# 512 window columns instead of 516, attention heads in pairs, the last pairs' attention after the keys and values

## The chip, the cores and the metric

The kernel runs on all 8 cores of one Trainium2 chip. Every core runs the same program on its own share of the tokens; no core talks to another. The metric is the device time of the slowest core in microseconds (us), as the median of several runs. Engines are named as in the profile: PE is TensorE's matmul, PEld its weight load, DVE is VectorE, ACT is ScalarE, POOL is GpSimd, SP is SyncE, whose queue issues the weight loads.

## The reference

One inference step of a two-layer decoder, for a prompt of 512 tokens and 8 samples of one token each, all in fp32 with width 1024:

```python
for i in range(2):
    x = x + 0.5 * swiglu(rmsnorm(x), ffn1_wg[i], ffn1_wu[i], ffn1_wd[i])
    h = rmsnorm(x)
    if i == 0:   # stick-breaking attention, 16 heads of 64
        q, k = rmsnorm per head of h @ wq, h @ wk;  v = h @ wv
        z = q.k / 8 + bias_h                       # masked to s < t
        a = sigmoid(z) * prod over s < j < t of (1 - sigmoid(z_j))
        x = x + (a @ v) @ attn_w_o
    else:        # causal conformer convolution, 31 taps
        x = x + conv_module(h, ...)
    x = x + 0.5 * swiglu(rmsnorm(x), ffn2_wg[i], ffn2_wu[i], ffn2_wd[i])
    x = x + sigmoid(rmsnorm(x) @ ple_w_gate[i]) * (p[i] @ ple_w_proj[i])
```

The prompt attends to itself. A sample attends to 512 past tokens, which lie in four pages of 128 tokens in a paged cache of keys and values; a page table says which. Keys, values and the last inputs of the convolution are outputs too.

## The kernel before, in words

**Share of a core.** A core owns 64 prompt tokens and one sample. Because the convolution looks back 30 tokens, it computes QN = 94 prompt tokens from the attention on, and keys and values need all tokens before them. So it has a *window* of the last 512 prompt tokens up to its own, and behind them its sample and three columns of zeros: T = 516 columns. `A` = 96 columns (94 prompt tokens, the sample, a zero) are *active* after the keys and values.

**Precision.** An fp32 product is made of three fp32r matmuls: high part times high part, low times high, high times low. ScalarE makes the high part of each weight unit (L909, a unit is 128 x 2048 numbers, 1 MB), VectorE the low part (L1282). Three split buffers exist. Raw units arrive in four buffers `w_raw`, and from unit `MORE_FROM` on in four more, `w_more`, which lie over the window's normed activations `h_hi` and `h_lo` and so can be filled only when the last key or value unit has been used. SP issues the loads in order of units and waits for each buffer.

**Stages.** (1) First feed-forward block over the window, weights stationary: `window_tile` (L514) makes for each 128 x 128 weight tile six matmuls, three products of two halves of 258 columns, as one PSUM bank holds 512 fp32 columns. An output takes two banks; there are three such slots. 22 hidden tiles of two outputs with 8 weight tiles each, then 8 outputs of 22 tiles. (2) Queries, four units with active columns stationary and 512 columns of weights moving (`active_unit`, L588). (3) Eight units of keys and values in 16 tiles, each cut into two *halves* of 24 matmuls, with the attention between them. (4) Output projection, feed-forward block, embedding gate, the second layer: all with active columns stationary, each unit 12 matmuls of 512 columns.

**Order of stage 3.** `KV` lists the tiles, `STEPS` says what follows after which half (L128 to L157), and all engines walk the same list, each doing its own part in its own queue:

- `half` t: half a tile on PE; after an odd one DVE evacuates the tile (L1456) and for a key ACT squares it.
- `sums` m, `keys` m: sum of squares over a head by a matmul (L626), logarithm and exponential on ACT (with a load of its function table on either side), product on DVE (L1385).
- `value_t` m: the value tile turned on PE (L653) and copied by ACT.
- `scores` h: PE makes a head's logits (L666) and adds the mask (L667) into one of two banks; ACT makes both sigmoids (L1019, L1023); DVE runs the product along the row as a scan (L1397) and multiplies (L1403).
- `turned` h: the weights turned by PE (L677), copied by ACT (L1030). `out` h: times values (L687); every second head ACT and DVE take the pair's high and low part (L1034, L1407).
- `spread`: the sample's query is spread over all partitions (L641, L1390). `page` g: POOL gathers a page of keys and multiplies it with the query (L1752), DVE reduces it over a head (L1412). Two buffers exist, and a gather waits for the reduction of the page before it. `softplus`, `later`: the sample's products along its tokens, then ACT's exponential gives `aw`. POOL then multiplies four pages of values (L1766) and adds them (L1769), seven instructions; `sample` sums over the partitions with 16 one-column matmuls (L704).
- `hi`, `lo`: one weight unit split by ACT and by DVE.

The heads run just behind their keys: the score of the last head stands after half 29, and after the last half only the last four outputs are left. PE's slots for key, value and sum tiles are two pairs of banks, so a new tile waits until the one before the last has been evacuated (`slot_free`).

## Time and profile before

| | |
|---|---|
| median of 3 runs | 995.48 us (994.59 to 996.32) |
| the profiled execution | 994.66 us, slowest core's span 993.1 us |
| PE busy | 939.0 us, 95% of the span |
| PEld busy | 786.8 us, 79% |
| DVE busy | 641.3 us, 65% |
| ACT busy | 480.9 us, 48% |
| POOL busy | 100.3 us, 10% |
| chain that ended last | PE 74%, DVE 11%, DMA 5%, issue 5%, ACT 4% |

The page gives one execution on the slowest core. Busy shares are means over stages with different limits, so the stage windows and the chain of waits say more than they do. The chain follows the last instruction back to what released each step. Durations of matmuls in the timeline overlap, since they are pipelined; what one costs in a row of many is read from the length of a piece of the chain, divided by its count.

### The profile page before, as it was taken

The numbers are of one execution on the slowest core, as the hardware profiler recorded it, in microseconds if no ns is written. First come the engines' busy times: TensorE is split into PE (matmuls) and PEld (weight loads), VectorE is DVE, ScalarE is ACT, GpSimd is POOL, SyncE is SP. The second block draws the span as 40 slices with busy tenths as digits, with TensorE's granted clock in tenths as the row PEclk, the third lists the DMA queues.
The fourth block names the chain that finished last, engine by engine and source line by source line (L and its number), as shares of the span: only waits on it lengthen the run. The fifth ranks groups of instructions, "written<-read, shape, count | busy, mean of one in ns | idle before, by whom it ended". The sixth has DMA issues, their size and how long they took to land.

```text
span 993.1 us, 15606 instructions; the slowest of 8 cores (985.9 to 993.1 us)
## 1 busy us (share of the span) xinstructions
PE 939.0 (95%) x6022; PEld 786.8 (79%) x6022; DVE 641.3 (65%) x526; ACT 480.9 (48%) x490; POOL 100.3 (10%) x64
## 2 busy tenths in 40 slices
PE   3999999999999999999999889999899989699997
PEld 3999999999999999798877676777567655466774
DVE  6644423444323446756655558989988887888996
ACT  3422211322212233543656247777787675567775
POOL 5000000000000004404205201000000006000000
PEclk9999999999999999999989799999999999799999
DMA  8422222222322222541231179999999999299993
GB/s 264 181 85 90 110 99 86 86 85 86 121 92 86 86 86 86 175 165 69 74 124 44 51 236 327 344 346 329 342 345 328 344 344 347 41 315 340 346 337 117
DMA packets 28967, 187.67 MB, mean 189 GB/s; under 512 B 4592, under 2 KB 4912, under 8 KB 7264
## 3 DMA queue, kind: packets, MB, share of 16 engines
q1 hardware_dynamic: 24992, 178.99, 52.8%
q0 software_dynamic: 1408, 4.89, 1.7%
q10 hardware_dynamic: 2496, 2.81, 1.0%
q8 instruction: 49, 0.80, 0.3%
q14 instruction: 22, 0.18, 0.1%
HBM read 185.50 MB, written 1.18 MB: 188 GB/s over the span
## 4 chain that ended last, share of the span: by engine, by line
PE 74%; DVE 11%; DMA 5%; issue 5%; ACT 4%; ACTq 0%; DVEq 0%; SPq 0%
PE ps L514 45%; PE ps L588 22%; DVE w_lo L1282 5%; DMA w_raw<-weights 4%; PE ps L666 2%; PE ps L599 2%; ACT w_hi L909 2%; DMA x<-xt 1%; DVE sg_m L1397 1%; PE ps L687 1%; DVE y_raw L1639 1%; PE ps L626 1%; PE ps L677 1%; PE ps L780 0%; DVE stats L1293 0%
## 5 line engine op out<-in xcount | busy, mean ns | idle before, releaser
L1282 DVE TENSOR_TENSOR w_lo<-w_raw,w_hi 128x2048 fp32r<-128x2048 f32 x107 | 244.3, 2292 | 58.4 <-ACT w_hi L909 57.7
L909 ACT ACTIVATE w_hi<-w_raw 128x2048 fp32r<-128x2048 f32 x107 | 204.0, 1910 | 105.9 <-PE ps L514 74.2
L514 PE MATMUL ps<-h_hi,w_hi 128*128 128x258 f32 x960 | 199.3, 289 | 17.4 <-DVE h_lo L1288 15.5
L514 PE MATMUL ps<-h_lo,w_hi 128*128 128x258 f32 x960 | 195.8, 286 | 0.0
L514 PE MATMUL ps<-h_hi,w_lo 128*128 128x258 f32 x960 | 195.1, 285 | 0.0
L514 PEld LDWEIGHTS ps<-h_hi,w_hi 128*128 128x128 f32 x960 | 151.0, 192 | 21.1 <-issue 20.7
L514 PEld LDWEIGHTS ps<-h_lo,w_hi 128*128 128x128 f32 x960 | 151.7, 192 | 0.0
L514 PEld LDWEIGHTS ps<-h_hi,w_lo 128*128 128x128 f32 x960 | 150.8, 192 | 0.0
L1282 DVE TENSOR_TENSOR w_lo<-w_more,w_hi 128x2048 fp32r<-128x2048 f32 x57 | 129.7, 2288 | 16.8 <-ACT w_hi L909 16.1
L588 PE MATMUL ps<-w_hi,n_hi 128*96 128x512 f32 x312 | 124.6, 399 | 9.7 <-DVE n_lo L1514 5.6
L588 PE MATMUL ps<-w_hi,n_lo 128*96 128x512 f32 x312 | 123.0, 394 | 0.0
L909 ACT ACTIVATE w_hi<-w_more 128x2048 fp32r<-128x2048 f32 x57 | 108.9, 1913 | 27.9 <-PE ps L588 21.1
L588 PE MATMUL ps<-w_lo,n_hi 128*96 128x512 f32 x312 | 122.1, 391 | 0.0
L588 PEld LDWEIGHTS ps<-w_hi,n_hi 128*96 128x96 f32 x312 | 50.2, 161 | 35.3 <-issue 16.0
L1336 DVE TENSOR_TENSOR ur<-ps,r_bc 128x516 f32<-128x516 f32 x22 | 15.3, 695 | 91.9 <-PE ps L514 91.9
L514 PE MATMUL ps<-a_lo,w_hi 128*128 128x258 f32 x352 | 71.1, 283 | 0.0
L514 PE MATMUL ps<-a_hi,w_hi 128*128 128x258 f32 x352 | 71.1, 283 | 0.0
L514 PE MATMUL ps<-a_hi,w_lo 128*128 128x258 f32 x352 | 71.0, 283 | 0.0
L969 ACT ACTIVATE a_hi<-prod 128x516 fp32r<-128x516 f32 x22 | 14.0, 636 | 113.0 <-DVE prod L1341 113.0
L588 PEld LDWEIGHTS ps<-w_lo,n_hi 128*96 128x96 f32 x312 | 50.7, 162 | 22.0
L588 PEld LDWEIGHTS ps<-w_hi,n_lo 128*96 128x96 f32 x312 | 50.2, 161 | 19.0
L514 PEld LDWEIGHTS ps<-a_lo,w_hi 128*128 128x128 f32 x352 | 54.8, 190 | 0.0
(210 smaller groups left out, 1147.2 us busy)
## 6 DMA issues: line engine op xcount, KB each, us to landing
w_raw<-weights SPq DMA_DIRECT2D x109, 1024.0 KB, 11.7
w_more<-weights SPq DMA_DIRECT2D x60, 1024.0 KB, 15.9
...
```

The lines of the kernel that those rows point to most:

```text
L514: ins = pe.matmul(ps[:, s + b, 0:HALF], wt[:, pair_slot(u), w], mv[:, k, b * HALF:(b + 1) * HALF], start=first and n == 0, stop=last and n ...
L588: ins = pe.matmul(out, st[:, k, :], wt[:, pair_slot(u), w0:w0 + width], start=first and n == 0, stop=last and n == 2)
L599: ins = pe.matmul(ps[0:A, bank, 0:width], full[:, k, :], raw(u)[:, w0:w0 + width], start=first, stop=last)
L626: ins = pe.matmul(ps[:, banks_of(o) + b, 0:HALF], head_ones, prod[:, m % 2, b * HALF:(b + 1) * HALF], start=True, stop=True)
L666: pe.matmul(ps[0:QN, 4 + h % 2, :], q_t[r, hp, 0:QN], k_t[r, hp, 0:SEQ], start=True, stop=False)
L677: ins = pe.transpose(ps[:, 6, c * QN:(c + 1) * QN], sg_p[0:QN, h % 3, c * P:(c + 1) * P], ident[0:QN, 0:QN])
L687: ins = pe.matmul(ps[r, 7, 0:QN], v_tok[:, c, h * HD:(h + 1) * HD], a_t[:, h % 2, c, :], start=c == 0, stop=c == PG - 1)
L909: act.activation(w_hi[:, n % SPLIT, :], raw(u), ACT.Copy).then_inc(split_hi, 1)
L969: act.activation(a_hi[:, f, :], prod[:, q % 2, :], ACT.Copy).then_inc(a_hi_ok, 1)
L1282: dve.tensor_tensor(w_lo[:, n % SPLIT, :], raw(SPLITS[n]), w_hi[:, n % SPLIT, :].bitcast(F32), ALU.subtract).then_inc(split_lo, 1)
L1336: dve.tensor_tensor(halves(ur[:, :]), slot(o + 1), halves(r_bc[:, :]), ALU.mult).then_inc(evac, 1)
L1397: dve.tensor_tensor_scan(row, row, zero_row, 1.0, ALU.mult, ALU.max).then_inc(scan_ok, 1)
```

## The change

The window becomes 512 columns, and a core has two sample places, NS = 2. On cores 0 to 6 the sample's columns stand in the first two columns of the window, which hold no prompt token that the core needs (before the prompt begins there are only zeros); on the last core the window is full and it has no sample of its own, so core 0 takes the samples 0 and 7, and every other core holds one sample in both places. The first value rows are multiplied by a `kept` column, 0 for the two sample rows. Small copies bring the two sample columns behind the window in x, h_hi and h_lo (`hi_copied`, `lo_copied`, `x_copied`), where the active columns end. Each window output takes one bank, of which there are six, and a weight tile takes three matmuls of 512 columns.

Two samples mean eight pages of keys in one after the other, two spreads of the query, fourteen instructions of value products and four more gathers, and 32 one-column matmuls.

Heads are treated in pairs: four score matmuls, then two masks; two sets of output matmuls interleaved; four score banks instead of two. `STEPS` is new: pair 5's output, pairs 6 and 7, and the sample's sum stand after the last half. `MORE_FROM` is two units lower, so the extra buffers take their first unit two units earlier.

```diff
-A = QN + 2
-T = SEQ + 4
-HALF = T // 2
+NS = 2
+A = QN + NS
+T = SEQ + NS
...
-MORE_FROM = U_OUT + 6
+MORE_FROM = U_OUT + 4
...
-    7: (("keys", 0), ("spread", 0),),
-    8: (("scores", 0), ("keys", 1), ("value_t", 0), ("page", 0),),
-    9: (("hi", 0),),
-    10: (("value_t", 1), ("page", 1), ("scores", 1), ("lo", 0), ("scores", 2), ("turned", 0),),
-    12: (("out", 0),),
-    13: (("hi", 0), ("turned", 1), ("sums", 2), ("sums", 3),),
-    14: (("lo", 0), ("keys", 2), ("keys", 3), ("out", 1), ("scores", 3), ("turned", 2), ("page", 2),),
-    15: (("value_t", 2),),
-    16: (("out", 2), ("turned", 3), ("scores", 4),),
-    17: (("hi", 0), ("page", 3),),
-    18: (("lo", 0), ("out", 3), ("turned", 4), ("scores", 5),),
-    19: (("sums", 4), ("sums", 5), ("softplus", 0),),
-    20: (("keys", 4), ("keys", 5), ("value_t", 3), ("scores", 6),),
-    21: (("turned", 5), ("out", 4), ("hi", 0), ("turned", 6), ("scores", 7), ("scores", 8),),
-    22: (("lo", 0), ("out", 5), ("turned", 7),),
-    23: (("later", 0), ("out", 6), ("turned", 8), ("scores", 9), ("sums", 6), ("out", 7), ("sums", 7),),
-    24: (("keys", 6), ("keys", 7),),
-    25: (("hi", 0), ("scores", 10), ("scores", 11),),
-    26: (("turned", 9), ("lo", 0), ("value_t", 4), ("scores", 12), ("turned", 10), ("out", 8),),
-    27: (("out", 9), ("turned", 11),),
-    28: (("value_t", 5), ("turned", 12), ("scores", 13), ("scores", 14), ("out", 10),),
-    29: (("scores", 15), ("hi", 0), ("out", 11), ("turned", 13), ("sample", 0),),
-    30: (("lo", 0), ("sampled", 0), ("value_t", 6), ("turned", 14),),
-    32: (("out", 12), ("out", 13), ("turned", 15), ("value_t", 7), ("out", 14), ("out", 15), ("hi", 0), ("lo", 0),),
+    7: (("keys", 0), ("spread", 0)),
+    8: (("keys", 1), ("value_t", 0), ("scores", 0), ("page", 0)),
+    9: (("hi", 0), ("page", 1)),
+    10: (("value_t", 1), ("lo", 0), ("turned", 0), ("page", 2)),
+    11: (("turned", 1),),
+    12: (("out", 0), ("page", 3), ("spread", 1)),
+    13: (("hi", 0), ("sums", 2), ("sums", 3), ("scores", 1)),
+    14: (("lo", 0), ("keys", 2), ("keys", 3), ("turned", 2), ("page", 4)),
+    15: (("value_t", 2), ("turned", 3), ("page", 5)),
+    16: (("out", 1), ("scores", 2), ("page", 6)),
+    17: (("hi", 0), ("turned", 4)),
+    18: (("lo", 0), ("turned", 5), ("scores", 3), ("page", 7)),
+    19: (("out", 2), ("sums", 4), ("sums", 5), ("softplus", 0)),
+    20: (("keys", 4), ("keys", 5), ("value_t", 3), ("turned", 6), ("later", 0), ("weights", 0)),
+    21: (("hi", 0), ("turned", 7), ("scores", 4)),
+    22: (("lo", 0), ("out", 3)),
+    23: (("sums", 6), ("sums", 7), ("turned", 8), ("scores", 5)),
+    24: (("keys", 6), ("keys", 7), ("turned", 9)),
+    25: (("hi", 0),),
+    26: (("lo", 0), ("value_t", 4)),
+    28: (("value_t", 5), ("out", 4), ("turned", 10)),
+    29: (("hi", 0),),
+    30: (("lo", 0), ("value_t", 6), ("turned", 11)),
+    32: (("value_t", 7), ("out", 5), ("scores", 6), ("hi", 0), ("lo", 0), ("sample", 0), ("sampled", 0), ("turned", 12), ("scores", 7),
+         ("turned", 13), ("out", 6), ("turned", 14), ("turned", 15), ("out", 7)),
...
-                    for b in range(2):
-                        ins = pe.matmul(ps[:, s + b, 0:HALF], wt[:, pair_slot(u), w], mv[:, k, b * HALF:(b + 1) * HALF],
-                                        start=first and n == 0, stop=last and n == 2)
+                    ins = pe.matmul(slot(o), wt[:, pair_slot(u), w], mv[:, k, 0:SEQ], start=first and n == 0, stop=last and n == 2)
...
+                if hp == 1:
+                    pe.wait_ge(qb_ok, NS)
                 pe.wait_ge(k_ok, hp + 1)
-                if h > 1:
-                    pe.wait_ge(sp_ok, h - 1)
-                pe.matmul(ps[0:QN, 4 + h % 2, :], q_t[r, hp, 0:QN], k_t[r, hp, 0:SEQ], start=True, stop=False)
-                pe.matmul(ps[0:QN, 4 + h % 2, A0:SEQ], ident_b[0:QN, 0:QN], before_b[0:QN, 0:QN], start=False,
-                          stop=True).then_inc(z_mm, 1)
+                if hp > 1:
+                    pe.wait_ge(sp_ok, 2 * hp - 2)
+                for h in (2 * hp, 2 * hp + 1):
+                    r = head_rows(h)
+                    pe.matmul(ps[0:QN, score_bank(h), :], q_t[r, hp, 0:QN], k_t[r, hp, 0:SEQ], start=True, stop=False)
+                for h in (2 * hp, 2 * hp + 1):
+                    pe.matmul(ps[0:QN, score_bank(h), A0:SEQ], ident_b[0:QN, 0:QN], before_b[0:QN, 0:QN], start=False,
+                              stop=True).then_inc(z_mm, 1)
...
+            def query_spread(s):
+                dve.wait_ge(qb_mm, s + 1)
+                if s:
+                    dve.wait_ge(kq_ok, PG * s)
+                bank = SPREAD_BANKS[s]
...
-            pool.wait_ge(qb_ok, 1)
-            for g in range(PG):
+            for g in range(NS * PG):
+                if g % PG == 0:
+                    pool.wait_ge(qb_ok, g // PG + 1)
                 pool.wait_ge(page_got[g % 2], 16 * (g // 2 + 1))
                 pool.tensor_tensor(page[:, g % 2, :], page[:, g % 2, :], q_bc[:, :], ALU.mult).then_inc(kq_ok, 1)
```

The rest of the diff carries the second sample through the other stages (taps, outputs, page sums) and puts `aw` and `s_conv` elsewhere in memory.

## Rows read from the trace of the kernel before

**Rows 1.** Windows: stretch, length, busy of PE, PEld, DVE, ACT, POOL, clock, DMA share, GB/s.
```profile
220.00:320.00 100.00, 100.00 (x831) 100.00 (x831) 38.46 (x36) 23.04 (x19) 0.00 (x0) 1.00 0.25 87
421.00:578.30 157.30, 150.02 (x1044) 126.37 (x1043) 94.92 (x96) 72.65 (x114) 40.38 (x17) 0.95 0.26 91
511.00:518.00 7.00, 7.00 (x25) 5.02 (x25) 4.99 (x5) 3.29 (x6) 0.00 (x0) 0.53 0.00 0
552.00:556.00 4.00, 0.43 (x3) 0.46 (x4) 3.19 (x4) 0.00 (x0) 0.66 (x1) 0.97 0.60 240
556.00:566.00 10.00, 10.00 (x35) 6.27 (x34) 1.64 (x2) 3.47 (x7) 0.00 (x0) 0.50 0.10 21
...
609.00:690.00 81.00, 80.66 (x366) 56.90 (x367) 73.52 (x47) 63.02 (x47) 0.00 (x0) 1.00 1.00 340
722.00:808.00 86.00, 84.49 (x375) 57.75 (x374) 74.09 (x46) 63.86 (x46) 0.00 (x0) 1.00 1.00 340
```

**Rows 2.** Chain that ended last, long pieces: start us, length us, what.
```profile
33.15 370.79 PE ps L514 x3072
...
418.43 17.38 PE ps L514 x144
...
638.34 11.10 PE ps L588 x48
```

**Rows 3.** The same chain, short pieces: head sums, spread, scores, output, sample.
```profile
436.47 1.77 PE ps L626 x8
...
444.35 1.72 PE ps L641 x4
...
456.85 1.02 PE ps L666 x2
...
465.41 0.79 PE ps L687 x8
...
569.87 1.71 PE ps L704 x16
```

**Rows 4.** Timeline of PE around the end of the keys and values.
```profile
578.19 1.25 PE L687 MATMUL ps<-a_t,v_tok 128*64 128x94 f32 x16
579.78 0.51 PE L677 MATMUL ps<-con,sg_p 94*128 94x94 f32 x4 [0.34 <-ACT a_t L1030]
580.29 0.63 PE L653 MATMUL ps<-con,sq 128*128 128x128 f32 x4
...
584.03 0.45 PE L588 MATMUL ps<-w_hi,o_hi 128*96 128x512 f32 x1 [0.96 <-DVE o_lo L1407]
```

**Rows 5.** Timeline of POOL, key pages 2 and 3: gather, product.
```profile
456.87 0.97 POOL L1744 DMA_INDIRECT page<-cache_k,index  x1 [4.52 <-DVE zs L1412]
460.95 2.99 POOL L1752 TENSOR_TENSOR page<-page,q_bc 128x1024 f32<-128x1024 f32 x1 [3.11 <-DMA page<-cache_k,index]
464.09 3.45 POOL L1744 DMA_INDIRECT page<-cache_k,index  x1 [0.15 <-issue]
473.88 2.94 POOL L1752 TENSOR_TENSOR page<-page,q_bc 128x1024 f32<-128x1024 f32 x1 [6.33 <-DMA page<-cache_k,index]
```

**Rows 6.** Timeline of POOL, value products, the first two and the last.
```profile
532.68 4.13 POOL L1766 TENSOR_TENSOR page<-page,aw 128x1024 f32<-128x1024 f32 x2 [33.84 <-ACT aw L1046]
...
547.82 4.84 POOL L1769 TENSOR_TENSOR page<-page 128x1024 f32<-128x1024 f32 x1
```

**Rows 7.** Timeline of DVE: scan and product beside POOL's products, and a scan alone.
```profile
542.59 3.38 DVE L1397 TENSOR_TENSOR_SCAN sg_m<-sg_m,zero 94x512 f32<-94x512 f32 x1
546.15 2.07 DVE L1403 TENSOR_TENSOR sg_p<-sg_p,sg_m 94x511 f32<-94x511 f32 x1 [0.17 <-DVE sg_m L1397]
...
564.19 1.22 DVE L1397 TENSOR_TENSOR_SCAN sg_m<-sg_m,zero 94x512 f32<-94x512 f32 x1 [8.82 <-ACT sg_m L1019]
```

**Rows 8.** Timeline of SP's queue: first loads into the extra buffers.
```profile
578.33 3.15 SPq L495 DMA_DIRECT2D w_more<-weights  x4
```

391 lines of the change are left out of this document (215 added, 176 removed).

## Prediction

> **What bounds the kernel now.** I read four views in this order. The windows come first: they say which stage is bound by which engine. In the first feed-forward block TensorE is busy all of 100 us with 831 matmuls, while the DMA share is 0.25; after the attention the DMA share is 1.00 and TensorE is busy 80.66 of 81 us [rows 1]. So the first half of the program is TensorE alone, and the second is TensorE with the weight stream at its heels. Second the chain of waits: one unbroken piece of TensorE, 370.79 us for 3072 matmuls of 258 columns, and from 418.43 us on the keys and values [rows 2]. Third the small pieces between them [rows 3, 4]. Last GpSimd and VectorE, because the change doubles what GpSimd does [rows 5 to 7]. Between 421 and 578 us TensorE is busy 150.02 of 157.30 us at a mean clock of 0.95: it ran at 0.53 for 7 us, stood nearly still for 4 us and then ran at 0.50 (1.2 GHz) for 10 us [rows 1]. That stretch is where this change is decided.
>
> **Times.** The profiled run took 994.66 us, its span is 993.1 us, so 1.6 us lie around it; the median of the runs, 995.48 us, is 0.8 us more. The sum is made on the span.
>
> **1. One matmul of 512 columns for two of 258.** Two of the old ones take 2 x 370.79/3072 = 241.4 ns; one of 512 columns takes 11.10/48 = 231.3 ns at the same clock [rows 2]. Removed and added in the feed-forward block: 22 tiles x 2 x 8 x 3 and 22 x 8 x 3 = 1584 pairs, all on the path. 1584 x 10.1 ns = 16.0 us gained. The price has one doubt: the 512-column row has 96 stationary columns, the new matmuls have 128. Bounds: nothing gained (0), and 29 us if a wide matmul had no fixed part at all (the two widths lie on 0.4354 ns a column and 8.4 ns; 512 x 0.4354 = 222.9, so 18.5 ns a pair). I take 16.0, the row with the same moving width. The block has no other limit: VectorE is busy 38.46 of 100 us and DMA 0.25 [rows 1], and no wait is added in it. The query units now wait for two small copies of the sample columns, and the turning of x for another: 0.3 us lost.
>
> **2. From the first key tile to the first matmul of the projection.** Before: 418.43 to 584.03, 165.6 us [rows 2, 4]. TensorE's own work after, step by step:
> - 32 half tiles x 12 x 0.2313 = 88.8;
> - head sums, four pairs at 1.77 = 7.1; the spread of the query twice, 2 x 1.72 = 3.4 [rows 3];
> - scores of pairs 0 to 5: 12 heads at 1.02 and some 0.1 of mask = 13.4 [rows 3];
> - outputs of pairs 0 to 4 at 1.25, what two adjacent heads take [rows 4], where one head alone takes 0.79 [rows 3] = 6.2;
> - weights turned, 12 at 0.45 (0.51 in the row with its start) = 5.4; values turned, 7 at 0.63 = 4.4 [rows 4]; query turned and small sample products 1.3.
> Sum 130.0 us; the last key or value half would end at 548.4 with no stall. The same count for the kernel before (768 x 0.1207 = 92.7, sixteen heads of scores 17.9, twelve outputs 9.5, fifteen turned 6.8, the rest 16.5) is 143.4, and it ended at 578.3, so 16.5 us of 159.9 were stalls and half clock. 3.3 + 3.6 + 5.0 = 11.9 us of these are the three windows [rows 1]; about 4.6 are small waits.
>
> Stalls after. (a) The key pages of two samples come one after the other: from the gather's issue to the end of its product 7.1 us (456.87 to 463.94), and 12.7 us (464.09 to 476.82) where the issue took 3.45 us instead of 0.97 [rows 5]. VectorE meets page 3 in step 12 and behind it, in its own queue, the second spread of the query, which must not overwrite the first before page 3 is multiplied. Page 0 is reduced at about 458 (it now stands behind two heads of scores), so page 3 is multiplied at 458 + 7.9 + 7.1 = 473, and value tile 2 leaves PSUM at 476.4; TensorE wants that for head sum 3 at 471. Some 5.4 us lost; behind VectorE's wait are queued the evacuation, the sums and the scans, and TensorE waits for them. Pages 4 to 7 are met later than they are ready, by the same steps. (b) GpSimd's value products: before, seven instructions from 532.68 to 552.66, 20.0 us [rows 6]; now fourteen and four more gathers, some 46 us. Meanwhile a scan took 3.38 us where it takes 1.22, a product 2.07 [rows 7], and behind that TensorE lost the 3.6 + 5.0 us above. In the longer period lie ten such instructions of VectorE (four heads, two keys) where six lay: 1.6 x 8.6 = 14 us. (c) the small waits, 4.6. Sum 24 us. Bounds: 12 (no page wait, the product period costing no more than before) and 38 (each step laid out in its queue: 5.4 in step 12, 1 and 3.7 behind ScalarE in steps 11 and 18, 3 in step 19, 8 to 10 at head sum 7 in step 23, 7 at value 4 in step 26, and 8 of half clock). I take 24. Keys and values end at 572.4.
>
> Then the tail. Before, from 578.33 to 584.03, 5.7 us. Now pair 5's output, and pairs 6 and 7 whole, in a dependent line: value 7 out, turned, copied 2.2; output 1.25; scores 2.2; four sigmoids; ScalarE's weight split (its queue holds the copies of the turned weights behind it); the sample product, 32 matmuls or 2 x 1.71 [rows 3], in that gap; turn, scores of pair 7 until 11.9; four sigmoids, copy, output 6 until 16; last scan and product 16.4 (VectorE's own split stands before them); turn, copy, output 7 19.3; high and low part 20.2. With part of it at half clock 22 us; bounds 20 and 27. The projection starts at 594.4, which is 10.4 us later than before, on this axis.
>
> The Trainium skill speaks against part (b): GPSIMD Engine Reference, Specifications, has the SBUF interfaces shared with VectorE, with contention for instructions with two SBUF inputs. By that rule each of the ten such instructions (eight scans and products, two keys) waits for a GpSimd product, 2 us each: 20 us instead of 14, and the sum would be 6 us more, 995. The trace agrees on the sharing, by the scan's 3.38 us against 1.22 [rows 7].
>
> **3. Weight stream.** The extra buffers now open at the end of the keys and values and take units +4 to +7. Eight loads are queued from there, so at the projection's start about three more units lie ready than before. Between 722 and 808 TensorE made 375 matmuls in 86 us; at the pace of 609 to 690 (366 in 81) that is 83 us [rows 1]. These 3 us are the loads' share; 0 to 3 come back, I take 1.5. The first load of this stream went out at 578.33 [rows 8].
>
> **4. Small things.** Sample taps for two samples, pages twice the size, one more output: 0.3 us in the convolution (VectorE is on the path there); the loads and stores lie beside other work. The columns saved on VectorE and ScalarE are worth nothing, as neither bounds.
>
> **Sum.** -16.0 + 0.3 + 10.4 - 1.5 + 0.3 = -6.5 us: span 986.6, run 988.2, on the median 989 us.
>
> **Rivals.**
> - *Few stalls, and pairs overlap.* Both heads of a pair stand back to back in different rows of the array, and the outputs in different columns. The profile before never has two such scores adjacent, and its one such case, two outputs in 1.25 us, overlaps little. If one of four passes is hidden (0.43 us of two heads), eight pairs give 3.4; stalls at 13 and a tail of 20 give 13 more: 989 - 16 = 973. The Trainium skill, TensorEngine Tiling (Array Packing), Key Properties, says that tiles operate independently and can load and multiply in parallel; by that rule the overlap would be had. No row here shows it.
> - *The second sample and the tail eat the gain (slower).* Place: VectorE's queue in steps 12, 23 and 26, then the tail. Price: stalls 38 and tail 24 to 27 give 14 + 2 to 5 more than the sum: 1005 to 1008. For: each wait has its row; against: the laid-out order assumes that every delay adds. It decides if the projection starts more than 17 us later than 584 on the old axis, that is after 585 on the new one.
> - *Loads decide instead.* The tail is longer than the eight loads queued, so the stream stops and the lead, not the start, sets the end. Loads move 340 GB/s, 3.1 us a unit, so eight are in after 25 us. Two units more are behind than before: keys end + 6.2 + 230. TensorE: keys end + tail + 222. Loads set the end only with a tail under 14 us; then some 981.
> - *Wide matmuls are no faster.* The loading of 128 stationary columns shows up: part 1 gains nothing and the keys 4 us less: 989 + 16 + 4 = 1009.
>
> **Chances.** Forecast (982 to 996) 0.42; few stalls 0.25; slower through sample and tail 0.25; loads 0.03; wide matmuls 0.05. The bounds 12 and 20 with the overlap give 971, the bounds 38 and 27 give 1008; what lies outside, wide matmuls among it, has under 2 in 10. Range 971 to 1008. A measurement of this kernel tells about 0.2% (2 us) from no change. Faster: most of the forecast (0.34) with few stalls and loads, 0.60; same 0.10; slower 0.30.
>
> **What would show it.** 512-column matmuls at 231 ns in the first block and its end 16 us earlier; POOL's last value product some 46 us behind its first, scans of 3.4 us beside it; a wait of TensorE for VectorE near step 12; 20 to 27 us between the last key or value matmul and the projection; no loads waited for before 808. It is wrong if the 512-column matmul takes 241 ns, if keys and values end before 548 or after 575 on the new axis, or if a pair's scores take 1.6 us.

## The result, and the profile after

The changed kernel takes 1015.97 us (median of four runs, 1014.74 to 1024.18) against 995.9 us of the kernel before on the same chip. The comparison of the runs gives 1.0218 times as long, 95% interval 1.0137 to 1.0298; the two medians alone divide to 1.020. It is slower clear of the scatter; whether by more than 2% is not decided. The forecast was 989 us in a range of 971 to 1008, so the time lies outside the range and on the other side of the kernel before.

In some executions of every kernel one or more pairs of cores show a lower granted clock than the others and take about ten us or more longer (in the profiled one of the changed kernel, 1024.18 us, cores 6 and 7 had 0.80 from 600 to 723 us), so what follows is read from core 5 (span 1010.3 us; before 993.1) and from the medians of cores 0 to 5, and the last column of the table below, "clocks alike", is the ratio of the two medians over the executions in which no core did.

Windows of core 5 after, columns as in [rows 1]: the same stretch of the first block, the key and value stage, the stretch from there to the projection, and the two longest stops of TensorE with what follows them.

```profile
220.00:320.00 100.00, 100.00 (x437) 81.72 (x436) 39.56 (x37) 23.05 (x19) 0.00 (x0) 1.00 0.27 97
402.08:577.57 175.49, 135.22 (x613) 96.70 (x611) 102.76 (x90) 70.57 (x112) 68.92 (x36) 0.88 0.30 98
577.57:599.33 21.76, 13.83 (x113) 9.82 (x113) 11.07 (x14) 10.00 (x20) 0.00 (x0) 0.78 0.89 282
533.00:540.00 7.00, 6.32 (x18) 3.20 (x19) 1.04 (x2) 6.43 (x9) 6.06 (x5) 0.59 0.60 225
555.00:562.00 7.00, 5.46 (x15) 4.51 (x16) 3.38 (x3) 0.84 (x3) 0.00 (x0) 0.50 0.44 37
```

In the block TensorE is as full as before, with half the matmuls. In the key and value stage it is busy 135.22 of 175.49 us, at a mean clock of 0.88 where it was 0.95 [rows 1]. The chain that ended last, after:

```profile
33.31 354.02 PE ps L528 x1536
...
433.93 1.03 PE ps L684 x4
...
478.47 0.87 PE ps L708 x16
```

The first line answers to [rows 2]: 354.02 us for 1536 matmuls, 230.5 ns each, 16.8 us less. The next two answer to [rows 3]: L684 are the scores of a whole pair, 1.03 us, where one head took 1.02; L708 is a pair's output, 0.87 us against 1.25 [rows 4]. (The profile shows an fp32 matmul as two records: x4 are the two score matmuls of a pair, x16 the eight of its output, and the x32 of the sample's sum sixteen one-column matmuls, eight for each sample.)

The timeline of PE, after, for two waits near step 12, the two longest waits and the end of the tail (it answers to [rows 4]):

```profile
452.66 0.92 PE L708 MATMUL ps<-a_t,v_tok 128*64 128x94 f32 x16 [3.42 <-ACT a_t L1057]
...
459.50 1.10 PE L640 MATMUL ps<-prod,con 128*128 128x512 f32 x2 [0.60 <-DVE sq L1494]
...
533.68 2.05 PE L640 MATMUL ps<-prod,con 128*128 128x512 f32 x2 [11.57 <-ACT prod L1021]
...
556.54 1.08 PE L666 MATMUL ps<-con,sq 128*128 128x128 f32 x4 [9.06 <-DVE sq L1494]
...
582.70 3.70 PE L726 MATMUL ps<-con,page 128*128 128x1 f32 x32
...
599.33 0.71 PE L601 MATMUL ps<-w_hi,o_hi 128*96 128x512 f32 x1 [0.96 <-DVE o_lo L1446]
```

Head sum 7 waits 11.57 us, value 4's turning 9.06 us, and the projection starts at 599.33, where the sum had 594.4 on the axis of before, about 578 on this one. What stands before head sum 7 is in the timeline of DVE, after (it answers to [rows 7]):

```profile
517.54 2.43 DVE L1436 TENSOR_TENSOR_SCAN sg_m<-sg_m,zero 94x512 f32<-94x512 f32 x1 [3.63 <-ACT sg_m L1046]
520.14 3.10 DVE L1442 TENSOR_TENSOR sg_p<-sg_p,sg_m 94x511 f32<-94x511 f32 x1 [0.17 <-DVE sg_m L1436]
523.16 3.35 DVE L1436 TENSOR_TENSOR_SCAN sg_m<-sg_m,zero 94x512 f32<-94x512 f32 x1
526.69 3.10 DVE L1442 TENSOR_TENSOR sg_p<-sg_p,sg_m 94x511 f32<-94x511 f32 x1 [0.17 <-DVE sg_m L1436]
529.71 2.28 DVE L1313 TENSOR_TENSOR w_lo<-w_raw,w_hi 128x2048 fp32r<-128x2048 f32 x1
...
532.08 0.67 DVE L1494 TENSOR_TENSOR gr<-ps,r_bc 128x512 f32<-128x512 f32 x1
```

TensorE was done with key tile 7 and stood still from 522.1 us on; the tile's eviction (L1494, at 532.08) stands behind both scans and products of pair 4, and these and the gaps between them take 12.2 us instead of 4.0 (e1, below), because GpSimd is weighing value pages beside them. Timeline of POOL, after (answers to [rows 5, 6]): two key pages, the first and the last of the value products.

```profile
449.49 0.97 POOL L1783 DMA_INDIRECT page<-cache_k,index  x1 [0.15 <-issue]
453.81 2.38 POOL L1792 TENSOR_TENSOR page<-page,q_bc 128x1024 f32<-128x1024 f32 x1 [3.35 <-DMA page<-cache_k,index]
456.34 0.97 POOL L1783 DMA_INDIRECT page<-cache_k,index  x1
...
512.60 3.77 POOL L1810 TENSOR_TENSOR page<-page,aw 128x1024 f32<-128x1024 f32 x2 [6.02 <-ACT aw L1073]
...
551.77 2.60 POOL L1814 TENSOR_TENSOR page<-page 128x1024 f32<-128x1024 f32 x1
```

The kernel before had such a place too, behind a value tile. Its timelines of DVE and of PE:

```profile
550.35 3.39 DVE L1397 TENSOR_TENSOR_SCAN sg_m<-sg_m,zero 94x512 f32<-94x512 f32 x1
...
554.52 0.68 DVE L1456 TENSOR_TENSOR sq<-ps,r_bc 128x516 f32<-128x516 f32 x1
...
555.57 0.92 PE L653 MATMUL ps<-con,sq 128*128 128x128 f32 x4 [3.66 <-DVE o_lo L1407]
```

The eviction at 554.52 stood behind the lengthened scans and products of [rows 7] and one more scan of 3.39 us, and TensorE waited 3.66 us.

**Where the time went.** Three numbers come out of a window between two markers: idle time (length less PE's busy), loss to the clock (busy times one less the granted clock) and work at full clock (busy times the clock). The markers are the first key half, the last value half and the first projection matmul. Medians of cores 0 to 5, in us (each column its own median, so they add up to within 1 us); the two columns after the stretch are all runs of that kernel:

| kernel | key and value stage | idle | clock | work | tail | stretch | median time | against before (interval) | clocks alike |
|---|---|---|---|---|---|---|---|---|---|
| before | 160.0 | 7.3 | 7.6 | 145.0 | 5.8 | 165.8 | 995.9 | | |
| after | 175.5 | 39.7 | 17.8 | 118.9 | 22.8 | 199.6 | 1015.97 | 1.0218 (1.0137 to 1.0298) | 1.020 |
| e1 no products | 154.8 | 23.2 | 8.5 | 122.7 | 23.0 | 178.3 | 997.73 | 1.000 (0.9935 to 1.0065) | 1.001 |
| e2 one sample's keys | 167.0 | 35.2 | 13.2 | 119.1 | 22.6 | 189.8 | 1007.24 | 1.004 (0.9979 to 1.0101) | 1.011 |
| e3 halves | 176.3 | 39.3 | 16.5 | 121.0 | 23.5 | 199.5 | 1032.04 | 1.0289 (1.0171 to 1.0407) | 1.037 |
| e4 filled | 179.4 | 30.0 | 12.7 | 137.1 | 24.2 | 203.6 | 1021.49 | 1.0174 (1.0079 to 1.0269) | 1.027 |
| e5 filled in the wait | 175.2 | 26.3 | 11.2 | 137.5 | 22.5 | 197.5 | 1014.18 | 1.0212 (1.0185 to 1.0238) | 1.021 |
| e6 heads apart | 175.7 | 30.2 | 17.5 | 129.1 | 30.2 | 205.8 | 1022.39 | 1.0287 (1.0264 to 1.031) | 1.029 |
| e7 sums first | 169.3 | 32.3 | 13.7 | 123.3 | 23.5 | 193.7 | 1011.63 | 1.0178 (1.0152 to 1.0204) | 1.018 |
| e8 weighed by PE | 174.9 | 20.8 | 16.9 | 137.4 | 22.0 | 196.9 | 1014.72 | 1.0213 (1.0192 to 1.0234) | 1.022 |
| e9 one sample's products | 164.4 | 31.7 | 11.9 | 120.7 | 26.7 | 191.1 | 1009.99 | 1.0137 (1.0079 to 1.0196) | 1.010 |
| e10 no second sample | 156.0 | 26.5 | 11.7 | 119.0 | 26.6 | 182.7 | 1000.48 | 1.0012 (0.9997 to 1.0026) | 1.001 |
| e11 weighed by DVE | 159.3 | 26.1 | 11.3 | 121.5 | 31.1 | 189.1 | 1009.33 | 1.0096 (1.0074 to 1.0118) | 1.010 |
| e12 and early pairs | 166.6 | 29.4 | 11.0 | 126.9 | 19.8 | 186.1 | 1004.16 | 1.0061 (1.0039 to 1.0083) | 1.005 |
| e13 short tail | 167.0 | 29.1 | 11.0 | 127.1 | 10.0 | 177.0 | 994.57 | 0.9936 (0.9887 to 0.9986) | 0.998 |
| e14 pages spaced | 149.5 | 22.9 | 8.9 | 117.7 | 25.4 | 174.8 | 992.52 | 0.9955 (0.9893 to 1.0017) | 0.996 |
| e15 more from | 176.0 | 40.3 | 16.2 | 119.4 | 22.3 | 198.1 | 1030.44 | none given | 1.020 (one run) |
| e16 slack, short tail | 166.0 | 30.0 | 10.9 | 124.6 | 10.0 | 175.9 | 994.09 | 0.9968 (0.9915 to 1.002) | 0.997 |
| e17 slack | 177.4 | 43.5 | 17.4 | 116.2 | 24.8 | 201.9 | 1017.71 | 1.0216 (1.0124 to 1.0309) | 1.022 |

The kernel before had other medians on other chips (994.05 to 1007.0 us), so times are compared by their ratio, and the parts by the stretch. The medians of the stretch carry a scatter: in one execution of the changed kernel it is 197.1 to 202.5 us over the six cores, mostly by the tail, which takes 21.8 to 23.5 us on four cores and 26.6 and 26.9 us on two, whose granted clock there is 0.57 instead of 0.66 to 0.78. Differences of some 2 us between two medians show nothing. Before to after: the first key half 16.4 us earlier (416.5 to 400.1), the stretch 33.8 longer, what is behind it 1.5 longer (409.0 to 410.5), 18.9 in all, and the median span grew by 18.7 (991.8 to 1010.5).

### The profile page after: what moved, and what is told of

Its sections match the earlier page's. It is cut to its first block, busy times and chain, and to the rows that moved or that the text cites. A ratio compares the mean times of both kernels' runs of the same rounds, so it can differ in the third digit from the quotient of the medians.

```text
span 1022.3 us, 11700 instructions; the slowest of 8 cores (1008.1 to 1022.3 us)
## 1 busy us (share of the span) xinstructions
PE 933.2 (91%) x4052; PEld 689.6 (67%) x4052; DVE 656.0 (64%) x533; ACT 485.6 (48%) x502; POOL 128.0 (13%) x83
## 4 chain that ended last, share of the span: by engine, by line
PE 77%; DVE 11%; issue 6%; ACT 4%; DMA 2%; ACTq 0%; POOL 0%; DVEq 0%; POOLq 0%
PE ps L528 41%; PE ps L601 29%; DVE w_lo L1313 3%; DVE sg_m L1436 2%; PE ps L612 2%; DMA x<-xt 1%; ACT w_hi L932 1%; DVE y_raw L1678 1%; PE ps L708 1%; PE ps L684 1%; PE ps L640 1%; PE ps L803 1%; PE ps L696 1%; DVE zs L1451 0%; ACT sg_m L1046 0%
## 5 line engine op out<-in xcount | busy, mean ns | idle before, releaser
L528 PE MATMUL ps<-h_hi,w_hi 128*128 128x512 f32 x480 | 195.7, 408 | 17.1 <-DVE h_lo L1319 15.3
L528 PE MATMUL ps<-h_lo,w_hi 128*128 128x512 f32 x480 | 192.6, 401 | 0.0
L528 PE MATMUL ps<-h_hi,w_lo 128*128 128x512 f32 x480 | 192.4, 401 | 0.0
L528 PEld LDWEIGHTS ps<-h_hi,w_hi 128*128 128x128 f32 x480 | 92.7, 193 | 43.6 <-issue 22.9
L528 PEld LDWEIGHTS ps<-h_lo,w_hi 128*128 128x128 f32 x480 | 92.7, 193 | 21.3 <-issue 0.5
L528 PEld LDWEIGHTS ps<-h_hi,w_lo 128*128 128x128 f32 x480 | 92.2, 192 | 21.1
L528 PE MATMUL ps<-a_hi,w_hi 128*128 128x512 f32 x176 | 68.6, 390 | 0.0
L528 PE MATMUL ps<-a_hi,w_lo 128*128 128x512 f32 x176 | 68.5, 389 | 0.0
L528 PE MATMUL ps<-a_lo,w_hi 128*128 128x512 f32 x176 | 68.5, 389 | 0.0
L992 ACT ACTIVATE a_hi<-prod 128x512 fp32r<-128x512 f32 x22 | 13.9, 633 | 104.3 <-DVE prod L1372 104.3
L601 PE MATMUL ps<-w_hi,b_hi 128*96 128x512 f32 x132 | 54.2, 411 | 0.0
```

Of the source, the lines that this page charges most:

```text
L528: ins = pe.matmul(slot(o), wt[:, pair_slot(u), w], mv[:, k, 0:SEQ], start=first and n == 0, stop=last and n == 2)
L601: ins = pe.matmul(out, st[:, k, :], wt[:, pair_slot(u), w0:w0 + width], start=first and n == 0, stop=last and n == 2)
L992: act.activation(a_hi[:, f, :], prod[:, q % 2, :], ACT.Copy).then_inc(a_hi_ok, 1)
```

## The experiments

**GpSimd's value products (e1).**

```diff
-                    pool.tensor_tensor(by_head, by_head, aw[:, s, g, :]..., ALU.mult).then_inc(pv_ok, 1)
...
-                        pool.tensor_tensor(total, total, value_pages[n], ALU.add).then_inc(pv_ok, 1)
```

> The kernel after, with the ten... fourteen GpSimd instructions that weigh and add up the two samples' value pages left out (eight products, six additions); the gathers and the semaphores' order stay, so the samples' attention output is not the reference's. Theory A (GpSimd's two-input instructions lengthen VectorE's scans and weight products, and those four stand on VectorE's queue ahead of the key square that head sum 7 waits for): the scans of score pairs 4 and 5 fall from 2.4 to 3.4 us to about 1.2 us, head sum 7's wait from 11.6 us to 4 to 6 us, value 4's from 9.1 to 2 to 4 us, and the stretch from the first key half to the first projection matmul on an undisturbed core from 197 us to 183 to 186 us; time about 1002 us. Rival B (the waits are VectorE's queue order behind ScalarE's sigmoids, whatever the length of the scans): scans shorten but the two waits stay above 8 us, stretch above 193 us, time above 1011 us. Rival C (the second sample's work on GpSimd is not what costs; the first sample's was there before): no more than 3 us.

The stretch fell by 21.3 us and the time to that of the kernel before. Timeline of PE and of DVE of this kernel: head sum 7's wait, and the first scan and product.

```profile
525.93 2.04 PE L640 MATMUL ps<-prod,con 128*128 128x512 f32 x2 [3.36 <-ACT prod L1022]
...
517.97 1.22 DVE L1437 TENSOR_TENSOR_SCAN sg_m<-sg_m,zero 94x512 f32<-94x512 f32 x1 [3.62 <-ACT sg_m L1047]
519.37 0.69 DVE L1443 TENSOR_TENSOR sg_p<-sg_p,sg_m 94x511 f32<-94x511 f32 x1 [0.17 <-DVE sg_m L1437]
```

A scan takes 1.22 us for 2.43 to 3.37, a product 0.69 for 2.07 to 3.11; head sum 7 waits 3.36 us and value 4 not at all. Theory A holds; on core 5 the stretch went from 197.3 to 180.3 us, 3 us below the 183 to 186 that it asked for. Head sum 7 still waits 3.36 us, so that part does not come from the lengthening.

**The second sample's key pages (e2)**: GpSimd's loop over four pages instead of eight.

```diff
-            for g in range(NS * PG):
+            for g in range(PG):
```

> The kernel after, with the second sample's four key pages left out (their gathers, GpSimd products and VectorE reductions; its logits are set to zero instead, so the second sample's output is not the reference's). Theory A (the second round of key pages costs what the prediction gave it, 5.4 us, at the second spread and the page reductions that VectorE waits for): the stretch from the first key half to the first projection matmul falls from 197 to 190 to 193 us, time 1009 to 1012 us. Rival B (the page chain holds VectorE for much more, since every reduction waits for a gather of some 7 us): the stretch falls by 10 us or more, time under 1006 us. Rival C (nothing waits for it): within 2 us of the kernel after.

The median stretch fell by 9.8 us, past theory A's 4 to 7 and just short of B's 10 (on core 5, from whose 197 us the theories count, by 7.4), and idle time and clock loss by 9.1: the second sample's key pages cost more than the 5.4 us of the prediction, by a third to four fifths.

**The wide matmuls (e3).**

```diff
-                    ins = pe.matmul(slot(o), wt[...], mv[:, k, 0:SEQ], ...)
+                    for b in range(2):
+                        c = slice(b * SEQ // 2, (b + 1) * SEQ // 2)
+                        ins = pe.matmul(slot(o)[:, c], wt[...], mv[:, k, c], ...)
```

> The kernel after, with every matmul of 512 token columns of the first block and of the keys and values issued as two of 256 (part 1 of the change undone alone). If the wide matmuls are worth what the first block shows (16.6 us over 1536 of them), the block takes 369 to 372 us instead of 354, and with the key and value matmuls the time goes to about 1032 us, 1.6% above the kernel after. Rival (the gain in the block came from the later loads or from fewer columns, 512 for 516, not from issuing one instead of two): the block takes 354 to 358 us and the time stays under 1021 us.

The chain of this kernel:

```profile
32.32 367.21 PE ps L530 x3072
```

Of the 16.8 us gained in the block, 13.2 come back (a pair of 256 costs 239.1 ns, one of 512 costs 230.5); the other 3.6 go with the four columns less. The stretch didn't move (199.5 against 199.6): there the width is worth nothing that shows, since TensorE waits.

**TensorE's clock (e4, e5).** Small matmuls whose result isn't used, ahead of head sum 7 and value 4. The lines are those of e5 ahead of head sum 7:

```diff
+                if m == 7:
+                    pe.wait_ge(sp_ok, 8)
+                    filled(2, 150)
                 slot_free(o)
```

> The kernel after, with 170 small matmuls (128 columns, bf16, result unused) in TensorE's wait ahead of head sum 7 and 140 in its wait ahead of value 4's transposes, so that the engine isn't idle there. It asks what the lowered clock behind the two long waits costs. Theory A (the clock at half for 24 us behind these two waits lengthens TensorE's work, and that work is on the path): the granted clock stays 1.0 between 525 and 562 us on an undisturbed core, the stretch falls from 197 to 187 to 192 us, time about 1008 us. Rival B (the path there runs over VectorE and ScalarE, TensorE's slow clock lies beside them): the clock is full, but the stretch moves by less than 3 us, time within 3 us of 1016.

> The kernel after, with 150 small bf16 matmuls (9.6 us at the 64 ns each that the kernel before this one showed) into a free score bank ahead of head sum 7, this time before TensorE waits for that sum's bank, and 115 (7.4 us) ahead of value 4's transposes, before it waits for VectorE. Both lie inside waits of 11.6 and 9.1 us. Theory A (TensorE's half clock behind the two waits is on the path): the clock stays 1.0 there, the stretch from the first key half to the first projection matmul falls from 197 to 186 to 192 us on an undisturbed core, time 1005 to 1011 us. Rival B (it lies beside VectorE's and ScalarE's chain): clock full, stretch within 3 us of 197, time within 3 us of 1016.

In e4 they stood behind the wait for the bank, so they did not fill it; 18 us of added work made the stretch only 4.0 us longer. In e5 they lie inside. Timeline of PE of e5:

```profile
521.44 8.54 PE L637 MATMUL ps<-ident_b 128*128 128x128 bf16 x150
533.35 1.97 PE L647 MATMUL ps<-prod,con 128*128 128x512 f32 x2 [3.37 <-ACT prod L1031]
546.27 6.59 PE L637 MATMUL ps<-ident_b 128*128 128x128 bf16 x115
556.23 0.63 PE L676 MATMUL ps<-con,sq 128*128 128x128 f32 x4 [3.36 <-DVE sq L1504]
```

The loss to the clock fell from 17.8 to 11.2 us, the median stretch by 2.1 only, which is within the scatter (core 5: 196.9 for 197.3); head sum 7 starts at 533.35 as in the changed kernel. Rival B holds: behind those waits the slow clock lay beside VectorE's and ScalarE's chain.

**Pairs side by side (e6).** The lines are those of the output; in the scores, the first head's mask now stands between the two heads.

```diff
-                for c in range(PG):
-                    for h in (2 * hp, 2 * hp + 1):
+                for h in (2 * hp, 2 * hp + 1):
+                    for c in range(PG):
```

> The kernel after, with the two heads of a pair no longer issued by turns: a head's scores and mask are done before the other's begin, and the output's four chunks of one head before the four of the other (part of the change undone alone). If two matmuls on the two halves of TensorE's rows, or of its columns, run beside each other only when they are adjacent, a pair's scores take 2.0 us instead of 1.6 at full clock and its output 1.6 instead of 0.87 us; over eight pairs 9 us of TensorE's work, of which those between waits are hidden: time 3 to 9 us over the kernel after. Rival (what shortened them is something else): within 2 us, and a pair's output stays at 0.87 us.

Timeline of PE, the scores of pair 0, then output 2:

```profile
432.14 1.09 PE L684 MATMUL ps<-k_t,q_t 64*94 64x512 f32 x2
433.33 1.09 PE L684 MATMUL ps<-k_t,q_t 64*94 64x512 f32 x2
...
498.62 1.25 PE L707 MATMUL ps<-a_t,v_tok 128*64 128x94 f32 x16
```

With the mask of 94 rows between them, two heads' scores take 2.28 us from start to end, adjacent 1.03 to 1.10; work rose by 10.2 us in the stage and the time by 6 us. Adjacent matmuls on the two halves of the array do run beside each other, nearly wholly for the scores.

**The order of pair 4 and the sums (e7).**

```diff
-    21: (("hi", 0), ("turned", 7), ("scores", 4)),
+    21: (("hi", 0), ("turned", 7)),
...
-    23: (("sums", 6), ("sums", 7), ("turned", 8), ("scores", 5)),
-    24: (("keys", 6), ("keys", 7), ("turned", 9)),
+    23: (("sums", 6), ("sums", 7), ("scores", 4)),
+    24: (("keys", 6), ("keys", 7), ("turned", 8)),
...
-    26: (("lo", 0), ("value_t", 4)),
+    26: (("lo", 0), ("value_t", 4), ("turned", 9), ("scores", 5)),
```

> The kernel after, with the scores of pair 4 moved behind head sums 6 and 7 and those of pair 5 behind value 4's transposes, their turns one step later each; no work is added or removed. Theory A (the two long waits come from the order: the key square and value 4's eviction stand behind two scans and two products on VectorE's queue): both waits fall under 4 us, no new one of more than 4 us appears, the stretch falls from 197 to 185 to 190 us, time about 1007 us. Rival B (VectorE's and GpSimd's work there is long whatever its order, and the wait moves to value 4, value 5 or the outputs): the stretch within 4 us of 197.

On core 5 head sum 7 waits 1.56 us and value 4 2.03, but the turn of head 8 now waits 5.33 and value 5 2.01: of 20.6 us of waits 10.9 are left, 7.3 of them in other places. The median stretch fell by 5.9 us, between the two theories, core 5's by 1.3 (to 196.0), as B said. Order explains some of it; the lengthened scans are still there.

**Value pages weighed by TensorE (e8).**

```diff
+                for m in range(KD):
+                    for g in range(PG):
+                        ins = pe.matmul(ps[:, bank, 2 * m:2 * m + 2], value_pages[g][:, m * P:(m + 1) * P],
+                                        aw[:, s, g, 2 * m:2 * m + 2], start=g == 0, stop=g == PG - 1)
```

> The kernel after, with the value pages weighed and added up by TensorE instead of GpSimd: per sample 32 matmuls of 128 x 128 by two columns of weights, accumulated over the four pages, at steps 21 and 25, in place of fourteen GpSimd instructions and the sixteen one-column matmuls of the tail. Leaving GpSimd's products out gained 17 us of the stretch. Theory A (VectorE's scans, not TensorE's work, set the end there): the scans take 1.2 us, the added TensorE work of 32 more matmuls at 0.22 us for two records (3.54 us for 32 records of one column) is 10 us, part of it in waits that are left, and the stretch comes to 182 to 188 us, time 1002 to 1007 us. Rival (two-column matmuls or their weight loads at half clock cost twice that): stretch 190 us or more.

Timeline of PE of this kernel, the first sample's matmuls:

```profile
513.05 10.53 PE L726 MATMUL ps<-aw,page 128*128 128x2 f32 x64
```

Thirty-two such matmuls took 10.53 us, 0.33 us each, at a mean granted clock of 0.67; the second sample's took 9.37 us at 0.75. What VectorE won, TensorE lost: the stage's idle time fell by 19 us and its work rose by 18.5. The stretch is the rival's (190 us or more); how much of the price is the clock is not separated.

**Which sample costs what (e9, e10).** e9 leaves out the second sample's products (below), e10 its key pages too, as e2 does.

```diff
+                    if s:
+                        ...
+                        continue
                     pool.tensor_tensor(by_head, by_head, aw[:, s, g, :]..., ALU.mult).then_inc(pv_ok, 1)
```

> The kernel after, with the second sample's four products and three additions on GpSimd left out (its gathers stay; its output is not the reference's). With both samples' left out the stretch was 17 us shorter on core 5, and 14 on core 0. Theory A (the second sample's seven cost the 14 us that the prediction gave them, the first sample's next to nothing): the stretch falls from 197 to 182 to 185 us, time about 1002 us. Rival B (each sample's seven lengthen whatever VectorE does beside them, and those of the first lie on score pair 4 with head sum 7 waiting behind): the stretch falls by 6 to 10 us only, to 187 to 191 us, time 1006 to 1010 us.

> The kernel after, with the second sample's key pages and its value products both left out, so that GpSimd has the work of the kernel before; the wide matmuls, the order and the tail stay (the second sample's output is not the reference's). The prediction's sum without the second sample is 176 - 5.4 - 14 = 157 us for the stretch. Theory A (the prediction's miss of 21 us lies in the two samples' prices): the stretch is 157 to 165 us, time 976 to 984 us. Rival B (most of the miss lies in the new order itself: the waits for ScalarE's copies, the key square behind the scans, the lowered clock and the tail): the stretch is 172 to 182 us, time 992 to 1001 us.

Timelines of PE around head sum 7, in e9 and then in e10:

```profile
532.68 2.04 PE L640 MATMUL ps<-prod,con 128*128 128x512 f32 x2 [11.56 <-ACT prod L1023]
```

```profile
523.36 2.05 PE L640 MATMUL ps<-prod,con 128*128 128x512 f32 x2 [11.71 <-ACT prod L1023]
```

e9 gave 8.5 us, as B said; the wait of 11.6 us stays, so what e1 took off it (all but 3.36 us) belongs to the first sample's products. That work was in the kernel before as well, where an eviction behind lengthened instructions cost a wait of 3.66 us. The sum of 157 us that e10 is held against takes all 14 us of the prediction's part (b) out with the second sample (theory A of e9 reads (b) so too), but (b) stands for the products of both: 1.6 times the 8.6 us that they cost before. With 8.6 us left in, the sum is about 165 us. e10's stretch is 182.7, so some 17 of the 23.6 us by which the prediction missed the stretch (176.0 against 199.6) are there without a second sample. Most of the miss is in the new order, as B said.

**Value pages weighed by VectorE (e11), early pairs (e12), a short tail (e13).**

The first line is in all three kernels; the rest is e13's tail. The other pages are weighed at steps 22 to 31.

```diff
-    21: (("hi", 0), ("turned", 7), ("scores", 4)),
+    21: (("hi", 0), ("turned", 7), ("weigh", 0), ("scores", 4)),
...
-    30: (("lo", 0), ("value_t", 6), ("turned", 11)),
-    32: (("value_t", 7), ("out", 5), ("scores", 6), ("hi", 0), ("lo", 0), ("sample", 0), ("sampled", 0), ("turned", 12), ("scores", 7),
-         ("turned", 13), ("out", 6), ("turned", 14), ("turned", 15), ("out", 7)),
+    30: (("lo", 0), ("value_t", 6), ("turned", 13), ("weigh", 7), ("scores", 7)),
+    31: (("out", 6), ("hi", 0), ("lo", 0), ("sample", 0), ("turned", 14)),
+    32: (("value_t", 7), ("sampled", 0), ("turned", 15), ("out", 7)),
```

> The kernel after, with the fourteen products and additions of the value pages on VectorE instead of GpSimd, one page at a time at steps 21 to 31, where VectorE was idle for 15 us between 555 and 577 us; nothing is left out. If VectorE's own instruction of 128 x 1024 takes about 1.15 us (half of the 2.28 us of the 128 x 2048 one) and none of its scans is lengthened, it is 16 us of work instead of 17 to 20 us of lengthening, and mostly in idle time: the stretch comes to 181 to 187 us, time 999 to 1005 us. Rival (a wait for TensorE's banks behind each page): the stretch is 191 us or more.

> The kernel of the experiment before (value pages weighed by VectorE), with the scores of pairs 6 and 7 and outputs 5 and 6 moved out of the tail into steps 27 to 31, so that only value 7, the turns of heads 14 and 15 and output 7 stand behind the last value unit. If the tail waits for its own chain of scores, sigmoids, scans, turns and outputs, it falls from 22 to 8 to 11 us, and with TensorE's work moved forward (6 us) the stretch comes to 172 to 180 us, time 990 to 997 us, at or under the kernel before. Rival (the projection waits for the weights whose buffers open at the end of the value units): the stretch falls by less than 4 us against that experiment, or the stage behind grows by what the tail loses.

> The kernel with the value pages weighed by VectorE and early pairs, with its tail reordered: each output's copy on VectorE ahead of the next page, the last page weighed at step 30, the sample's sixteen one-column matmuls at step 31 behind the last value unit at full clock, the split of the next weights beside them. There the tail was 19.8 us, of which 4.7 us was value 7 waiting for an output's copy behind a page, and the sixteen matmuls took 6.9 us at half clock. Theory A (the tail is this chain): the tail falls to 10 to 13 us, the stretch from 186 to 177 to 181 us, time 994 to 998 us, under 0.996 of the kernel before. Rival (the weights that open at the end of the value units land too late: the projection's later units wait): the tail falls, but the stage behind grows by as much, time 1001 us or more.

Timelines of DVE and of PE in e13: a page's product and addition; head sum 7, the sample's sum, the last output and the projection.

```profile
522.87 1.21 DVE L1485 TENSOR_TENSOR page<-page,aw 128x1024 f32<-128x1024 f32 x1
524.18 1.23 DVE L1489 TENSOR_TENSOR page<-page 128x1024 f32<-128x1024 f32 x1
...
526.93 2.05 PE L641 MATMUL ps<-prod,con 128*128 128x512 f32 x2 [6.20 <-ACT prod L1022]
...
568.72 4.85 PE L727 MATMUL ps<-con,page 128*128 128x1 f32 x32
...
576.92 1.52 PE L709 MATMUL ps<-a_t,v_tok 128*64 128x94 f32 x16 [0.99 <-ACT a_t L1058]
579.40 0.71 PE L602 MATMUL ps<-w_hi,o_hi 128*96 128x512 f32 x1 [0.95 <-DVE o_lo L1447]
```

On VectorE a page costs 2.44 us and lengthens nothing: the scans beside it take 1.22 us. But it is queued ahead of key 7's eviction too, and head sum 7 still waits 6.20 us. e11 gained 10.5 us of stretch, less than expected, since the last pages came late and the tail grew to 31.1. e12 missed too: 186.1 where 172 to 180 was expected; its tail still held a wait of 4.70 us for a copy behind a page, and 6.88 us of the sample's matmuls at a granted clock of 0.50. e13 takes both out, tail 10.0 and stretch 177.0, as expected. It takes 0.9936 (0.9887 to 0.9986) of the time before by all runs, and 0.998 by the last column of the table (993.4 against 995.2 us). With nothing left out, e13 and e16 (0.997) are the only kernels here that are not slower than the one before, and they win some 2 to 3 us.

**The packing of the key pages (e14), the weight buffers (e15), slack (e16, e17).** e14 is e10 with its pages at the steps of the kernel before, without the second spread's wait, and with two pairs' scores earlier; in part:

```diff
...
-    10: (("value_t", 1), ("lo", 0), ("turned", 0), ("page", 2)),
+    10: (("value_t", 1), ("lo", 0), ("turned", 0), ("page", 1), ("scores", 1)),
...
-    12: (("out", 0), ("page", 3), ("spread", 1)),
+    12: (("out", 0),),
...
```

> The kernel of the experiment without the second sample, with its four key pages reduced at the steps of the kernel before (8, 10, 14 and 17 instead of 8, 9, 10 and 12), the second spread's wait gone, and the scores of pairs 1 and 2 issued one pair ahead (steps 10 and 15); nothing else is changed, and the work is the same. There TensorE was idle for 26.5 us of the key and value stage and lost 11.7 us to the lowered clock. Theory A (the reductions of pages 2 and 3 stand on VectorE's queue ahead of the evictions, the key square and the head's copy wait behind, so the early waits are the packing of the pages into steps 8 to 12): the waits before 475 us fall from 9 to at most 3 us, idle time to 14 to 18 us, the stage from 156 to 142 to 148 us, time about 991 us. Rival B (the waits are in the pair's own chain of turn, copy, turn, copy, output): idle stays over 22 us and the stage over 152 us.

> The kernel after, with the four extra weight buffers taken into use from the sixth unit behind the output units' start again, instead of the fourth (part 3 of the change undone alone). If the earlier opening is worth what the prediction gave it, 1.5 us, the time is 1 to 3 us over the kernel after; if the tail of 22 us covers the loads anyway, within 0.5 us; if the later units' place in the ring matters, the stages behind the projection shift against each other by up to 3 us.

> The kernel with the value pages on VectorE and the short tail, with three more moves and no work added: outputs 0 and 1 and the turns behind them half a unit to a unit later, so that the copy of a head's weights has a half unit of matmuls over it; head sums 6 and 7 ahead of the scores of pair 4; pair 5's scores at step 25. There TensorE's idle time in the key and value stage was 29 us and its loss to the clock 11 us. Theory A (the waits are places in VectorE's and ScalarE's queues, and slack takes them out): idle falls to 18 to 23 us, the stage from 167 to 157 to 162 us, time 985 to 990 us. Rival B (VectorE's work, 105 us of 167, with the key pages' chain behind it, sets the stage's pace): idle stays over 26 us, time within 3 us of that kernel.

> The kernel after, with only the first of these moves, steps 12 to 20: outputs 0, 1 and 2 one step later, the turns of heads 2 to 5 one to two steps later; pages, GpSimd's work and the tail as they are. The waits of 3.4, 2.8, 1.9 and 3.2 us for ScalarE's copies and the products before them, 11.3 us in all between 452 and 492 us, are what it goes at. Theory A: they fall to 5 us or less and the stage from 175.5 to 168 to 171 us, time about 1011 us. Rival B: the wait moves to the next turn or output, the stage within 2 us of 175.5.

e14: the stage fell by 6.5 us and idle time by 3.6, less than A asked for, and idle time stayed over 22 us, as B said; the wait ahead of output 0 grew from 3.40 us in e10 to 6.04 (core 5), since the scores moved ahead brought their scans ahead of the next key's eviction. e15 (the buffers' start back at U_OUT + 6): its times lie between 1015 and 1065 us and don't decide, but the stretch (198.1) and what is behind it (410.4 against 410.5) don't move by more than the scatter, so the earlier opening shows no gain. e17: idle time rose by 3.8 us and the stage by 1.9, as B said, though the waits moved elsewhere than it named: on core 5 to a head sum of step 13 (8.24 us for 0.60), a turn (5.18) and a head sum of step 19 (5.79 for 1.36). Timeline of DVE of e17, the eviction (L1494, at 459.29) behind page 3 and the spread:

```profile
457.02 1.22 DVE L1451 TENSOR_REDUCE zs<-page 128x16 f32<-128x1024 f32 x1 [6.68 <-POOL page L1792]
458.16 1.21 DVE L1429 SCALAR_TENSOR_TENSOR q_bc<-ps,vec 128x1024 f32<-128x1024 f32 x1
459.29 0.68 DVE L1494 TENSOR_TENSOR sq<-ps,r_bc 128x512 f32<-128x512 f32 x1
```

TensorE waited 8.24 us there. In e16 the same (8.12 us), and it stays within 1.1 us of e13's stretch: its rival B. What sets the pace there is in the chain that ended last, of the changed kernel:

```profile
441.99 4.15 DMA page<-cache_k,index
446.27 3.06 POOL page L1792
449.49 4.19 DMA page<-cache_k,index
453.82 2.39 POOL page L1792
```

From 442 to 456 us the chain runs over the gathers and products of pages 2 and 3, one page in 6.9 us (449.49 to 456.34), and TensorE isn't on it. So there the pages set the pace, through VectorE's queue, and not the place of an output.

## Why the prediction was wrong

- **Part 1, wide matmuls: right.** 16.8 us in the block for 16.0 (22 x 72 matmuls, less the 48 that stand ahead of the piece shown), start of the stage 16.4 earlier for 15.7. The split by e3 is 13.2 for the width and 3.6 for the columns; in the stretch itself the gain was lost in waits.
- **Part 2, work 130.0: wrong by 11, in the kernel's favour.** Measured 118.9. With the heads apart (e6) it is 129.1, so the count was right and the overlap of pairs is nearly all of the difference. The rival had it at one pass in four; the scores of a pair take 1.03 us, not 1.6 and not 2.04. The Trainium skill, TensorEngine Tiling (Array Packing), Key Properties, says that different tiles can load and multiply in parallel. The trace agrees, by 1.03 us for two heads against 1.09 for each one alone.
- **Part 2, stalls 24 (12 to 38): the step that failed.** Measured idle 39.7 and 17.8 lost to the clock, 57.5, above its upper bound; keys and values ended at 577.57 us on core 5, past the 575 that the prediction named as a sign of being wrong. What idle time and clock loss fall to without a piece of work prices each term, if the prices add (for the second sample's two pieces together e10 gives 19.3 us where e2 and e9 give 9.1 and 13.9).
  - *(c), small waits, 4.6: the largest miss.* With the products worth 25.8 us (57.5 less e1's 31.7) and the second sample's key pages 9.1 (less e2's 48.4), 22.6 are left. The prediction carried 4.6 us over from the order of before and did not lay out the new one for it. With no second sample at all (e10) idle and clock are 38.2 us, where 8.6 and 4.6 would make 13.2; with the pages spread (e14) 31.8, of which 11.7 are head sum 7. The kernel before had 14.9 in the whole stage. That the new order has fewer heads in flight, and so loses a microsecond or three at many steps, fits the waits listed but was not tested by itself; e17 shows that moving three outputs does not win them back.
  - *(b), GpSimd's products, 14.* It scaled the 8.6 us that TensorE lost in the kernel before by the number of lengthened instructions. Measured, 25.8 us of idle time and clock and 21.3 of the stretch (e1): 8.5 for the second sample (e9) and so 12.8 for the first, whose seven instructions now lie ahead of key 7's eviction, at head sum 7. The long bound held this wait at 8 to 10 us; it was 11.6.
  - *(a), key pages, 5.4.* The pages came no later than foreseen (a cycle of 6.9 us, foreseen 7.1), and the wait forecast at head sum 3 came to 0.60 us. But to get eight of them in, page 2 moved to step 10, page 3 to step 12, and VectorE's wait for page 2 holds an eviction, behind it a key square and a copy on ScalarE: 3.42 us ahead of output 0. e2 gives 9.1 us, 9.8 of the stretch.
- **Part 2, the price of one lengthened instruction: too low.** The 14 us were ten instructions at 1.4 us. Measured on VectorE, scans beside the products took 2.43 to 3.37 us for 1.22, products 2.07 to 3.11 for 0.69, two keys 3.48 for 1.40: 17.8 us over the ten instructions, 1.8 each. The Trainium skill, GPSIMD Engine Reference, Specifications, has the SBUF interfaces shared between the two engines, and the prediction estimated 2 us each and 20 in sum by it. The trace, with 1.8 us each and 21.3 us of the stretch, is nearer to that than to 14.
- **The tail, 22: right** (22.8; 21.8 on core 5, 26.9 where the clock was lowest), and most of it wasn't needed: e13's is 10.0, and what stands behind it takes 410.8 us as after the long one.
- **Part 3, -1.5: wrong.** e15 gives 0. With the small things the rest of the program is 1.5 longer, where -1.2 was foreseen; what makes it longer stays open.
- **Rivals.** "The second sample and the tail eat the gain" named the sign, the place and the point (585 on the new axis; it was 599.33), but its price was capped at 38 us of stalls, and it left the overlap out. It ends at 1005 to 1008 because it counted the waits that it had laid out and 8 us of half clock, where 17.8 were lost to the clock. "Few stalls, and pairs overlap" was right on the second half only. "Wide matmuls are no faster" is ruled out by e3, and "loads decide" by e13, whose tail is under the 14 us that it asked for with nothing added behind.
- **The sum again**: -16.4, then 118.9 + 57.5 + 22.8 = 199.2 against 165.8 before, then +1.5: +18.5 us, where the forecast had -6.5.

What stays open: why (c) is as large as it is, that is, how the 20 us that e14 still loses away from head sum 7 divide between the copies on ScalarE, the lowered clock and VectorE's own order. e5 shows the clock's share to be small only behind the two longest waits.
